# Router and experts of a mixture-of-experts layer in one block, with rows loaded a stage earlier and the norm taken channel-major

## What was changed

`router` and `experts` become one block, `moe`, with one program for each engine.

- The three rows that the router needs (`bc`) are loaded at the end of the mixer's block instead of the beginning of the router's. For this `bc` lives through the whole kernel, and four tiles of the Mamba mixer are placed in it.
- The norm's factor of each token goes into a diagonal matrix, and a matmul of x with it gives the transposed, scaled input; gain and offset are then applied with channels on partitions, half of them by ScalarE and half by VectorE, while the copies are made. For this the mixer's block turns all five rounds of the modulation rows into columns (`adac`), where it turned one round before.
- The logits are made in two halves of the channels, 64 experts each, side by side in the array, and two matmuls with `C_TWO` add them and turn them back.
- ScalarE's tables for Sigmoid and Silu are loaded by small activations ahead of their use.
- The token-major input (`hr`), which the gathers read, is made in pieces between the steps of the routing.
- The table is copied before the other results of its matmuls, and SyncE goes on to the loads of the experts at once. Expert 3's down matrix is issued after the loads of group 2 and no longer before the first load from the table. The shared expert's output matmuls are spread over four places.

```diff
-        c.adac = c.sb("adac", [P, 2 * KD])
+        c.adac = c.sb("adac", [P, 10 * KD])
+        c.bc = c.sb("bc", [P, 3, D])
...
-                router(nc, c, a, m, layer)
-                experts(nc, c, a, m, layer)
+                moe(nc, c, a, m, layer)
...
+    flat = c.bc[:].rearrange("p n d -> p (n d)")
+    CIN = 8 * (T + TAPS - 1)
+    b.cin = flat[:, 0:CIN].rearrange("p (a s l) -> p a s l", a=4, s=2)
+    b.zs = flat[:, CIN:CIN + 512].rearrange("p (t n) -> p t n", t=TT)
+    b.csT = flat[0:64, CIN + 512:CIN + 768]
+    b.dtr = flat[:, CIN + 768:CIN + 896].rearrange("p (i n) -> p i n", i=2)
...
             sp.wait_ge(ada_stored, 16 * 5)
+            sp.wait_ge(y_gated, G)
+            load_rows(sp, c, a, 0)
...
                     pe.wait_ge(yT_sb, g)
+                    if g in (1, 5):
+                        pe.wait_ge(adac_sb, 1 if g == 1 else 4)
...
+            def columns(r, n):
+
+                pe.wait_ge(ada_sb, r + 1)
+                for j in range(4):
+                    mm = pe.transpose(pt[:, n, P * j:P * (j + 1)], b.arow[:, P * j:P * (j + 1)], ident)
+                mm.then_inc(adac_ps, 1)
...
+                if g in (2, 6):
+                    pe.wait_ge(tr_sb, 4 * g + 4)
+                    columns(1 if g == 2 else 4, 3)
                 if busy:
...
+                if g in (0, 4):
+                    pe.wait_ge(y_sum, g + 1)
+                    columns(0 if g == 0 else 3, 0)
...
+            def take_columns(r, n):
+
+                dve.wait_ge(adac_ps, r + 1)
+                signal(dve, dve.tensor_copy(c.adac[:, 16 * r:16 * (r + 1)].rearrange("p (n j) -> p n j", n=4), pt[:, n, :].rearrange("p (j n r) -> p n j r", j=4, n=4)[:, :, :, 0]), adac_sb, r + 1)
...
+def load_rows(sp, c, a, layer):
+
+    for n in range(3):
+        sp.dma_start(c.bc[:, n, :], bc_row(a, (0, 6)[layer] + n)).then_inc(c.bc_landed[layer], 16)
...
+    diag = m.sg[:, 0:2 * P].rearrange("p (t n) -> p t n", t=TT)
+    half = m.act[:]
+    gain, offset = (c.adac[:, KD * ((1, 7)[layer] + n):KD * ((1, 7)[layer] + n + 1)] for n in range(2))
...
-            for n in range(3):
-                sp.dma_start(m.bc[:, n, :], bc_row(a, row + n)).then_inc(m.bc_landed, 16)
             sp.dma_start(m.rw[:].rearrange("p k e -> p (k e)"), a["router_w"][layer]).then_inc(w_landed, 16)
             sp.dma_start(m.gux[:], a["sh_gate_up"][layer]).then_inc(sgw_landed, 16)
             sp.dma_start(m.dn[3], a["sh_down"][layer]).then_inc(sgw_landed, 16)
             for n in range(FIXED):
                 if layer == 1:
                     load_gate_up(sp, c, a, layer, n, n)
-                if n == 3:
-                    sp.wait_ge(shared_done, TT)
-                load_down(sp, a, m, layer, n, n, m.dn_landed[n])
+                if n < 3:
+                    load_down(sp, a, m, layer, n, n, m.dn_landed[n])
+
+            sp.wait_ge(x_new, TT)
+            sp.dma_start(m.bc[:, 0, :], bc_row(a, (3, 9)[layer])).then_inc(m.bc_landed, 16)
+            sp.wait_ge(tab_ready, 1)
+            for g, (col, n) in enumerate(plan):
+                if g < 2:
+                    continue
+                own = range(before[g], before[g] + n)
+                e = [sp.value_load(m.tab[0:1, col + i:col + i + 1], min_val=0, max_val=E - 1) for i in range(n)]
+                for i, at in enumerate(own):
+                    if at >= GU_SLOTS:
+                        sp.wait_ge(gu_ps, home[at - GU_SLOTS] + 1)
+                    elif at == FIXED:
+                        sp.wait_ge(sgu_ps, 2)
+                    load_any_gate_up(sp, a, m, layer, at, e[i], m.gu_landed[at % GU_SLOTS])
+                for i, at in enumerate(own):
+                    if at >= DN_SLOTS:
+                        sp.wait_ge(y_ps, 2 * home[at - DN_SLOTS] + 2)
+                    elif at == FIXED:
+                        sp.wait_ge(h_lo, TT)
+                    load_down(sp, a, m, layer, at, e[i], m.dn_landed[at % DN_SLOTS])
+                if g == 2:
+                    sp.wait_ge(shared_done, 1)
+                    load_down(sp, a, m, layer, 3, 3, m.dn_landed[3])
 
         @block.tensor
         def _(pe):
-            for n in range(4):
+            pe.wait_ge(diag_ready, TT)
+            pe.wait_ge(x_sq, TT)
+            for n in (0, 2, 1, 3):
                 for k in (2 * n, 2 * n + 1):
                     for t in range(TT):
-                        if n == 0:
-                            pe.wait_ge(h_ready, t + 1)
-                            if t == 0:
-                                pe.wait_ge(x_sq, 2)
-                        mm = pe.transpose(pt[:, n, T * (k % 2) + P * t:T * (k % 2) + P * (t + 1)],
-                                          hreg[t][:, k // 2, P * (k % 2):P * (k % 2 + 1)], ident)
+                        mm = pe.matmul(pt[:, n, T * (k % 2) + P * t:T * (k % 2) + P * (t + 1)], c.x[:, t, P * k:P * (k + 1)], diag[:, t, :], start=True, stop=True)
                 mm.then_inc(ht_ps, 1)
             pe.wait_ge(w_landed, 16)
-            pe.wait_ge(ht_sb, 4)
+            for k in range(4):
+                pe.wait_ge(ht_act, k + 1)
+                pe.wait_ge(ht_dve, k + 1)
+                for side in range(2):
+                    mm = pe.matmul(pa[64 * side:64 * (side + 1), 0, 0:T], m.rw[:, k + 4 * side, :], c.hT[:, k + 4 * side, 0:T], start=k == 0, stop=k == 3)
+            mm.then_inc(lg_half, 1)
+            pe.wait_ge(lg_sb, 1)
             for t in range(TT):
+                mm = pe.matmul(pa[:, 1, E * t:E * (t + 1)], half[:, P * t:P * (t + 1)], c.cst[:, C_TWO:C_TWO + E], start=True, stop=True)
+            mm.then_inc(lg_ps, 1)
+
+            def shared_in(j):
                 for k in range(KD):
-                    mm = pe.matmul(pt[:, 0, E * t:E * (t + 1)], c.hT[:, k, P * t:P * (t + 1)], m.rw[:, k, :], start=k == 0, stop=k == KD - 1)
-            mm.then_inc(lg_ps, 1)
-
...
             pe.wait_ge(sgw_landed, 32)
             shared_in(0)
+            shared_in(1)
...
             mm.then_inc(cum_ps, 1)
-            shared_in(1)
+            shared_in(2)
...
+            def shared_out(t, h):
+                for j in range(2):
+                    mm = pe.matmul(pa[:, 2 * t + h, :], m.actT[:, j, P * t:P * (t + 1)], sdw[:, j, 512 * h:512 * (h + 1)], start=j == 0, stop=False, skip_group_check=True)
+                return mm
...
             pe.wait_ge(sact_ready, 1)
-            shared_out(0)
+            shared_out(0, 0)
...
+            shared_out(0, 1)
...
             gather(0)
+            shared_out(1, 0)
             turn(0)
+            shared_out(1, 1).then_inc(shared_done, 1)
...
+            ch.link(act.activation(m.wsl[:], c.cst[:, C_ONE:C_ONE + 1], ACT.Sigmoid))
+            for n in range(2):
+                act.wait_ge(ht_ps, 2 * n + 1)
+                for k in (2 * n, 2 * n + 1):
+                    signal(act, act.activation(c.hT[:, k, 0:T], pt[:, n, T * (k % 2):T * (k % 2 + 1)], ACT.Identity, bias=offset[:, k:k + 1], scale=gain[:, k:k + 1]), ht_act, k + 1)
+            act.wait_ge(lg_half, 1)
+            signal(act, act.copy(half, pa[:, 0, 0:T]), lg_sb, 1)
+            act.wait_ge(lg_ps, 1)
+            signal(act, act.activation(sc, pa[:, 1, 0:2 * E], ACT.Sigmoid), scores, 1)
+            ch.link(act.activation(m.wsl[:], c.cst[:, C_ONE:C_ONE + 1], ACT.Silu))
+            def high_row(t):
+                act.wait_ge(h_new, t + 1)
+                signal(act, act.copy(as4(m.hr[:, 0, t, :]), hreg[t]), h_hi, t + 1)
+
+            high_row(0)
+            act.wait_ge(sgu_ps, 1)
+            signal(act, act.activation(m.sg[:], pt[:, 1, :], ACT.Silu), sgu_act, 1)
+            act.wait_ge(tr_ps, 1)
+            signal(act, act.copy(m.trb[:].rearrange("p n t -> p (n t)"), pt[0:E, 0, :].bitcast(BF16)), tr_sb, 1)
+            high_row(1)
...
+            for t in range(TT):
+                signal(dve, dve.tensor_scalar(diag[:, t, :], ident, m.nrm[:, 14 + t:15 + t], None, ALU.mult), diag_ready, t + 1)
+            for n in range(2, 4):
+                dve.wait_ge(ht_ps, 2 * (n - 1))
+                for k in (2 * n, 2 * n + 1):
+                    signal(dve, dve.tensor_scalar(c.hT[:, k, 0:T], pt[:, n, T * (k % 2):T * (k % 2 + 1)], gain[:, k:k + 1], offset[:, k:k + 1], ALU.mult, ALU.add), ht_dve, k - 3)
+
+            def scale_row(t):
+                ch.link(dve.scalar_tensor_tensor(out=hreg[t], in0=as4(c.x[:, t, :]), scalar=m.nrm[:, 14 + t:15 + t], in1=as4(m.bc[:, 1, :]), op0=ALU.mult, op1=ALU.mult))
+
+            def shift_row(t):
+                signal(dve, dve.tensor_tensor(hreg[t], hreg[t], as4(m.bc[:, 2, :]), ALU.add), h_new, t + 1)
+
+            def low_row(t):
+                dve.wait_ge(h_hi, t + 1)
+                signal(dve, dve.tensor_tensor(as4(m.hr[:, 1, t, :]), hreg[t], as4(m.hr[:, 0, t, :].bitcast(F32)), ALU.subtract), h_lo, t + 1)
+
+            scale_row(0)
+            shift_row(0)
+            dve.wait_ge(scores, 1)
...
```

(163 more changed lines are left out.)

300 lines of the change are left out of this document (71 added, 229 removed).

## The program it belongs to

```python
x = x + g1 * rms_norm(yl, norm_mix_post[i])                 # yl: the mixer's output
hl = rms_norm(x, norm_ffn_pre[i]) * (1 + sc2) + sh2          # sh, sc, g: rows made from silu(c) @ ada_w + ada_b
scores = sigmoid(hl @ router_w)                              # (256, 64)
sel = scores + router_b
# the 4 best of 8 groups (by the sum of each group's best two), then the 8 best experts in those
gate = scores[chosen] / sum(scores[chosen]) * 2.5
routed = sum over the chosen e of gate * ((silu(hl @ w_gate[e]) * (hl @ w_up[e])) @ w_down[e])
shared = (silu(hl @ s_gate) * (hl @ s_up)) @ s_down
x = x + g2 * rms_norm(routed + shared, norm_ffn_post[i])
```

## Where the time went without the edit

| what | value |
|---|---|
| time, median of 3 runs | 1729.3 us (1729.11 to 1730.48) |
| the profiled execution: its own time, its span | 1730.77 us, 1729.0 us |
| busy: PE, PEld, DVE, ACT, POOL | 88%, 47%, 40%, 26%, 4% |
| bytes moved, mean rate | 527.00 MB, 305 GB/s |
| idle of the gate/up matmuls that a weight load ended | 22.8 us (`gu`) and 7.7 us (`gux`) |

### Its profile

The page is one execution under the profiler, slowest core; times in us unless marked ns, Lnnn a source line. Parts: engine busy times, 40 slices in busy tenths (PEclk is TensorE's granted clock), DMA queues, the critical chain, the costliest instruction groups (busy, mean ns, idle before and its releaser), DMA issues. The chain is left out here.

```text
span 1729.0 us, 19551 instructions
## 1 busy us (share of the span) xinstructions
PE 1525.6 (88%) x7288; PEld 813.8 (47%) x7288; DVE 698.6 (40%) x1338; ACT 456.3 (26%) x816; POOL 62.3 (4%) x78
## 2 busy tenths in 40 slices
PE   4999999999589998998999857685999989989995
PEld 2665655565264443443444346533544444434441
DVE  2677777785242222222222139933422122222222
ACT  3333333332121212221122155322122112212221
POOL 0000000000000000000000007600000000000000
PEclk9999999999879999999999979876999999999998
DMA  9765666454318999999999570007599999999992
GB/s 378 277 234 221 247 256 256 195 219 183 153 71 334 426 426 423 427 421 427 424 409 426 246 291 2 1 0 299 207 380 426 427 424 423 426 427 414 420 425 124
DMA packets 55179, 527.00 MB, mean 305 GB/s; under 512 B 6485, under 2 KB 6805, under 8 KB 12458
## 3 DMA queue, kind: packets, MB, share of 16 engines
q1 hardware_dynamic: 55082, 525.72, 73.9%
HBM read 524.54 MB, written 1.16 MB: 304 GB/s over the span
## 5 line engine op out<-in xcount | busy, mean ns | idle before, releaser
L1220 PE MATMUL pt<-gu,bc 128*64 128x512 f32 (+2 forms) x1664 | 400.7, 610 | 24.6 <-DMA gu<-in_gate_up 22.8
L1220 PEld LDWEIGHTS pt<-gu,bc 128*64 128x64 f32 (+2 forms) x1664 | 128.8, 132 | 228.5 <-issue 190.6
L1303 DVE TENSOR_REDUCE wsl<-pt 64x1 f32<-64x3 f32 (+2 forms) x128 | 20.2, 158 | 458.4 <-PE pt L1231 456.1
L378 PE MATMUL pa<-hT,gu 128*128 128x512 f32 (+1 forms) x512 | 198.2, 543 | 1.9 <-ACT hT L577 1.9
L1220 PE MATMUL pt<-gux,bc 128*32 128x512 f32 (+1 forms) x384 | 177.0, 614 | 7.7 <-DMA gux<-in_gate_up 7.7
L1251 PE MATMUL pt<-dn,actT 128*64 128x512 f32 (+2 forms) x704 | 178.1, 607 | 1.0 <-ACT actT L1275 1.0
L378 PEld LDWEIGHTS pa<-hT,gu 128*128 128x128 f32 x512 | 97.2, 191 | 91.1 <-issue 86.9
L1315 DVE TENSOR_TENSOR ys<-pt,ys 128x512 fp32r<-128x512 f32 x108 | 74.7, 691 | 155.1 <-ACT ys L1280 155.1
L1271 ACT ACTIVATE sg<-pt 128x256 f32<-128x256 f32 x54 | 20.8, 384 | 404.1 <-PE pt L1220 404.1
L1205 PE MATMUL pa<-ys,st 128*128 128x512 f32 x432 | 116.4, 411 | 2.8 <-DVE ys L1315 2.8
L1187 PE MATMUL pt<-hr,sr 128*128 128x512 f32 x432 | 113.0, 403 | 2.6 <-DVE sr L1140 2.6
(11 more groups left out here) (315 smaller groups left out, 1678.6 us busy)
## 6 DMA issues: line engine op xcount, KB each, us to landing
gu<-in_gate_up SPq DMA_DIRECT2D x104, 2048.0 KB, 19.1
dn<-in_down SPq DMA_DIRECT2D x88, 1024.0 KB, 16.7
gux<-in_gate_up SPq DMA_DIRECT2D x24, 2048.0 KB, 16.9
hT<-in_down SPq DMA_DIRECT2D x40, 1024.0 KB, 16.9
dn<-in_ada_rest SPq DMA_DIRECT2D x28, 1024.0 KB, 16.7
gu<-in_w_in SPq DMA_DIRECT2D x7, 3072.0 KB, 10.4
gu<-in_ada_rest SPq DMA_DIRECT2D x12, 1024.0 KB, 10.1
decay<-cs_scr SPq DMA_DIRECT2D x16, 512.0 KB, 4.4
```

The source lines that it names most:

```text
L378: mm = pe.matmul(out[:, 0:2 * T - t0], w[:, k, :], c.hT[:, k, t0:2 * T], start=k == 0, stop=k == KD - 1)
L1220: mm = pe.matmul(pt[rows[i], 0, :], XT[:, k, rows[i]], m.gu[at % GU_SLOTS][:, 512 * k:512 * (k + 1)], start=k == 0, stop=k == KD - 1)
```

## On the chip

Change in run time: +0.92%.

The changed kernel takes 1744.9 us (median of 4 runs, 1744.24 to 1747.84) against 1729.3 us before (1729.11 to 1730.48, also the median of 4 runs). The ratio is 1.0092, with a 95% interval of 1.0075 to 1.011: it is slower by 15.6 us, and lies above the forecast range. The profiled execution has a span of 1743.6 us against 1729.0 us.

The account below looks back on a forecast made before the run. The prediction took a chain of waits to bound the router, loads the experts and TensorE the mixer. It summed 1729.3 us, 5 for the mixer and 0 for the layers' net to 1734 us, range 1721 to 1741.

Parts of the forecast that it names:

- The router's gain: Router, each layer: row wait gone, earlier transposes, fewer logit matmuls, table loaded ahead; group 0's gate/up ends about 9 us earlier.
- The late down matrix: Experts, group 1: expert 3's down matrix lands about 17 us later, near 560 us, and TensorE stands some 11 us.
- The clock in the stall: Experts, group 1: more than 7 us of the 9 is lost if TensorE's clock falls in the stall; no size given.
- how long the queue runs dry: Experts, behind the stall: the load of 559.1 us slips as far, and the queue runs dry for 4 to 5 us.
- the loads set the end of the experts: Experts from 560 us on: at 425 GB/s and DMA share 1.01, DMA time lost earlier does not come back.
- price of 7 us a layer: Experts: the dry queue and 2.5 us for the 1 MB eat 7 of the 9 us, net -2 to +2 a layer.
- The mixer: Mixer, bound by TensorE: 16 more transposes cost 3.7 us, with waits for their copies about 5 us.
- slower was the likeliest: Whole kernel: chances of slower 0.47, faster 0.33, within 0.2% 0.2.

## Review

### Why the prediction missed: the stall was seen, its price was not

The main cause of the slowdown is the new place of one load. Expert 3's down matrix (1 MB) was issued behind the loads of group 2, landed too late for group 1, and TensorE stood for 14.6 us in layer 0 and 15.2 us in layer 1. With this load alone issued earlier again, right behind the first load from the table, the kernel took 1715.7 us instead of 1744.9 us, 0.9% under the kernel before (ratio 0.9911, 0.9894 to 0.9928). With this load alone made late in the kernel before, that kernel went from 1730.4 to 1763.7 us, with waits of 14.6 and 14.9 us. So the rest of the change is worth about -15 us, and the late load +29 us.

Point by point:

- **The router's gain: right in mechanism, a little small.** The prediction had the gate/up of group 0 end about 9 us earlier in each layer, from the rows loaded ahead, earlier transposes, fewer logit matmuls and the table of Sigmoid loaded ahead. Counted from the router's start it was 11.3 us in layer 0 and 9.4 us in layer 1. One reading in it was off: it set eight logit matmuls against 32, but the 32 are records of the trace, two for each of 16 matmuls (L934), so 16 became 8. Their time fell from 7.06 to 2.10 us, and adding and turning the halves took 0.66 us.
- **The late down matrix: seen, and sized too short.** The prediction had it land 17 us after the gate/up load of rank 7 and TensorE stand for about 11 us. It took 20.0 us (533.0 to 553.0), and the wait was 14.6 us. The 17 us were the bytes at 425 GB/s; but the queue was empty when that gate/up load was issued, and in the 20.0 us it moved 397 GB/s, which is 7.9 MB and more than the 7.3 MB up to and with the down matrix, so by this count part of a load issued later came in before it had landed. In a variant in which 2 MB fewer stood ahead of it, the wait was 9.5 us.
- **The clock in the stall: named as a risk, left out of the sum.** TensorE's granted clock fell to 0.50, which is 1.2 GHz, while it stood, and the 16 matmuls behind the wait took 5.76 us instead of 3.65 us at 2.4 GHz. This is 2.1 us a layer. The Trainium skill (TensorE: Matmul & The Clock Gate, Loop structure matters more than you think) says of a loop with a long DMA wait that "PE goes cold"; the trace agrees.
- **The step that failed: how long the queue runs dry, and with it what the stall costs.** The prediction took it that the loads set the end of the experts, charged the time in which the queue would run dry, 4 to 5 us, and 2.5 us for the megabyte that moved: 7 us a layer. Measured, it was about 15 us a layer. TensorE fell 16.8 us back in layer 0 and 17.4 us in layer 1, and of these 34.2 us 29.2 us (85%) are the difference to the kernel with the load put back. In the same measure 33.3 of 35.4 us (94%) arrived with the load late in the kernel before, 20.2 of 24.9 us (81%) with 2 MB fewer ahead of it, and 10.9 of 14.2 us (76%) with additional matmuls and no additional byte. The queue's own loss was 13.2 us in layer 0, not 4 to 5 us, and it ran dry twice, from 555 to 570 and from 610 to 620 us, where the prediction had it once:

| loads, layer 0 | before | after |
|---|---|---|
| 552.5 to 590 us | 427 GB/s | 329 GB/s |
| 590 to 640 us | 424 GB/s | 385 GB/s |
| 620 to 970 us | 423 GB/s | 423 GB/s |
| last bytes of the experts landed | 976.4 us | 982.2 us |
| gate/up of the last group | 980.1 us | 986.0 us |

The first two rows are 5.6 MB less, or 13.2 us at 425 GB/s. With 2.5 us for the megabyte and the head start of 9.9 us taken off, the loads should end 5.8 us later, and they do. In layer 1 the same count (360 for 425 GB/s from 1280 to 1370 us, 2.5 us, and a head start of 3.3 us) gives 13.0 us, and they end 13.3 us later (1709.6 for 1696.3).
- **Why a full load queue did not absorb the stall.** SyncE issues a load only when TensorE has freed its slot, so a late TensorE makes the issues late: behind the stall they came 6.9 us later than before (559.0 for 552.0 us, 598.8 for 591.8), like the gate/ups of groups 2 to 6 in layer 0. The loads already issued did not bridge that: with TensorE alone delayed by 7.0 us in layer 0, and no additional byte, the queue lost 6.6 us.
- **Which of the two sets the pace is open.** For the loads speaks that the queue ran at 423 GB/s from 620 to 970 us in both kernels, with no gap in which a delay could be won back. For TensorE speaks that it hardly waited for them; its waits in the kernel before, from 620 to 1010 us (us in total, times, longest), are 15.5 us together:

```profile
PE pt L1220 <- DMA gu<-in_gate_up: 11.6, 6, 3.9
...
PE pt L1220 <- DMA gux<-in_gate_up: 3.9, 1, 3.9
```

Both accounts give the measured sum, and no run moved fewer bytes or made TensorE faster in this stretch. So the runs refute the prediction's price of 7 us a layer, and not its statement that the loads set the end.
- **The mixer: 5 us forecast, 1.4 us in the changed kernel's profile.** But in the kernel with the load put back, which has the same mixer, the router starts 4.3 us later than before (463.0 for 458.7), near the forecast. The last section shows that the clock differed between these profiles.

In sum: 1.4 - 11.3 + 16.8 - 9.4 + 17.4 = 14.9 us, against 14.6 us of span. With 17 us a layer in place of 7 the prediction's 1734 us become 1754 us, less 2.7 us for the larger gain of the routers and 3.6 us for the cheaper mixer 1748 us, for 1744.9 us measured. That slower was the likeliest was right; the size was not.

### What to carry to other kernels

When a load is moved, work out when it lands by the bytes that now stand ahead of it in the queue, and compare that with the instruction that needs it; the Trainium skill (DMA: Bandwidth & Descriptors, Queues, rings and completion order) says that each DMA engine consumes descriptors in ring order, and here 2 MB fewer ahead made the wait 5.1 us shorter. A DMA share of 1.0 does not show that the queue can take up a stall. Where loads are issued only as the computing engine frees their slots, a delay of that engine delays the loads too; here 76 to 94% of it reached the end, so charge it nearly in full. A load into a slot that has to be freed first belongs right behind the event that frees it, ahead of loads that are needed later.

### What the runs showed of the hardware

**The queue row of a load says nothing on its arrival.** Expert 3's down matrix was issued in a row of 1.60 us for three loads at 534.2 us and was waited for until 553.0 us. The Trainium skill (Perfetto Trace Analysis, Per-instruction lifecycle) says that on DMAs the whole data movement falls outside the profiled window; the trace agrees.

**The mixer's length differed with the clock in its first 50 us.** Windows of 30 to 40 and 40 to 50 us, in the kernel before, the changed kernel, and the changed kernel with the early load:

```profile
30.00:40.00 10.00, 5.92 (x22) 2.39 (x19) 4.06 (x12) 5.01 (x9) 0.00 (x0) 0.83 1.02 372
40.00:50.00 10.00, 10.00 (x61) 7.37 (x60) 0.00 (x0) 1.48 (x3) 0.00 (x0) 1.00 1.01 421
```

```profile
30.00:40.00 10.00, 7.12 (x37) 2.65 (x30) 4.07 (x12) 4.89 (x9) 0.00 (x0) 1.00 0.98 388
40.00:50.00 10.00, 10.00 (x70) 8.16 (x69) 0.00 (x0) 1.60 (x3) 0.00 (x0) 1.00 1.00 420
```

```profile
30.00:40.00 10.00, 7.18 (x33) 2.64 (x26) 4.07 (x12) 4.96 (x9) 0.00 (x0) 0.77 0.92 363
40.00:50.00 10.00, 10.00 (x48) 6.36 (x48) 0.00 (x0) 1.53 (x3) 0.00 (x0) 0.89 1.00 418
```

TensorE stands for 3 to 4 us of the first window in all three, and the granted clock falls in two of them and not in the changed kernel. The changed kernel and the one with the early load have the same mixer, and their routers start at 460.1 and 463.0 us. The two other kernels with this mixer fall in the same two classes: with 2 MB fewer ahead of the load the clock is 1.00 in both windows and the router starts at 459.9 us, and with the added matmuls it is 0.75 and 0.91, and 462.7 us. So a difference of 2 or 3 us in this stage between two profiles is not by itself the work of added instructions. That the clock makes the 2.9 us is read from these windows and was not tested, and why the clock held in two of the four profiles is open.
